# Suffix sums of a stick-breaking group placed two items later in the order of a hybrid decoder step

**Profile.** The page is one execution under the profiler, slowest core; times in us unless marked ns, Lnnn a source line. Parts: engine busy times, 40 slices in busy tenths (PEclk is TensorE's granted clock), DMA queues, the critical chain, the costliest instruction groups (busy, mean ns, idle before and its releaser), DMA issues.

```text
span 932.5 us, 21268 instructions
## 1 busy us (share of the span) xinstructions
PE 892.9 (96%) x8588; PEld 768.7 (82%) x8588; DVE 640.9 (69%) x1083; ACT 452.7 (49%) x771; POOL 62.8 (7%) x95
## 2 busy tenths in 40 slices
PE   5999999997999999898999999999999999999998
PEld 5999899997887667566655789988998899889986
DVE  5563377636756773765564662789988888988796
ACT  6422636312241376775562533463575456535751
POOL 0000112114500000000000000100110000000000
PEclk9999999999999999999999999999999999999999
DMA  8542787771200677548997704896889622543343
GB/s 270 181 136 69 160 200 199 242 137 57 84 6 2 216 249 269 188 157 290 308 388 258 263 7 137 212 277 181 243 211 254 196 91 92 177 138 92 130 145 144
DMA packets 73163, 164.47 MB, mean 176 GB/s; under 512 B 5918, under 2 KB 32126, under 8 KB 70890
## 3 DMA queue, kind: packets, MB, share of 16 engines
q1 hardware_dynamic: 59370, 124.26, 38.8%
q0 software_dynamic: 13696, 38.85, 17.6%
HBM read 156.55 MB, written 40.10 MB: 211 GB/s over the span
## 4 chain that ended last, share of the span: by engine, by line
PE 81%; DVE 10%; DMA 3%; ACT 3%; issue 2%; SPq 0%; DVEq 0%; ACTq 0%
PE PS L960 16%; PE PS L961 15%; PE PS L962 15%; PE PS L1152 7%; PE PS L1315 3%; PE PS L1387 2%; PE PS L1337 2%; PE PS L993 2%; PE PS L1423 2%; DMA Wraw<-tau 1%; PE PS L1275 1%; PE PS L1301 1%; PE PS L1627 1%; PE PS L1628 1%; PE PS L1292 1%
## 5 line engine op out<-in xcount | busy, mean ns | idle before, releaser
L961 PE MATMUL PS<-WL,U 128*128 128x512 f32 x224 | 87.5, 391 | 0.0
L960 PE MATMUL PS<-WH,U 128*128 128x512 f32 x224 | 87.5, 390 | 0.0
L2025 ACT ACTIVATE WH<-Wraw 128x1024 fp32r<-128x1024 f32 x56 | 58.0, 1055 | 50.0 <-PE PS L962 17.3
L2912 DVE TENSOR_TENSOR WL<-Wraw,WH 128x1024 fp32r<-128x1024 f32 x56 | 66.9, 1219 | 7.0 <-ACT WH L2025 7.0
L1152 PE MATMUL PS<-AR 64*64 64x64 f32 x1912 | 61.7, 219 | 6.4 <-issue 3.0
L1152 PEld LDWEIGHTS PS<-AR 64*64 64x64 f32 x1912 | 58.6, 135 | 9.7 <-issue 5.8
L960 PE MATMUL PS<-WR,HR 128*128 128x384 f32 (+1 forms) x184 | 63.7, 346 | 0.8 <-issue 0.8
L960 PE MATMUL PS<-h2H,WH 128*128 128x288 f32 x208 | 61.4, 295 | 0.9 <-DVE rc L3034 0.9
L961 PE MATMUL PS<-h2L,WH 128*128 128x288 f32 x208 | 61.2, 294 | 0.0
L962 PE MATMUL PS<-h2H,WL 128*128 128x288 f32 x208 | 61.2, 294 | 0.0
L1315 PE MATMUL PS<-cst,AR 128*128 128x128 f32 x384 | 54.6, 285 | 6.0 <-ACT W L1913 5.6
(11 more groups left out here) (436 smaller groups left out, 2307.8 us busy)
## 6 DMA issues: line engine op xcount, KB each, us to landing
AR<-in_cache_kv SPq DMA_DIRECT2D x120, 384.0 KB, 4.8
tau<-in_w_mlp_down POOLq DMA_DIRECT2D x24, 1024.0 KB, 9.3
Wraw<-tau SPq DMA_DIRECT2D x16, 1024.0 KB, 4.8
Wraw<-in_w_mlp_up SPq DMA_DIRECT2D x14, 1024.0 KB, 5.6
Wraw<-in_w_mlp_down SPq DMA_DIRECT2D x12, 1024.0 KB, 5.2
W<-in_w_in SPq DMA_DIRECT2D x6, 1536.0 KB, 9.7
QK<-in_cache_kv SPq DMA_DIRECT2D x8, 384.0 KB, 5.8
AR<-in_x_prompt SPq DMA_DIRECT2D x4, 512.0 KB, 7.1
```

What stands on the lines that cost most here:

```text
L960: mm(out, lH, rH, start=start, stop=False, skip_group_check=skip)
L961: mm(out, lH, rL, start=False, stop=False, skip_group_check=skip)
L2025: f(piece_half(WH, r, d, h), piece_half(Wraw, r, d, h), ACT.Copy).then_inc(w_hi, 1)
L2912: tt(piece_half(WL, r, d, h), piece_half(Wraw, r, d, h), piece_half(WH, r, d, h).bitcast(F32), SUB).then_inc(w_lo, 1)
```

**Timings so far.**

- median of 3 runs: 932.86 us (932.66 to 936.63)
- the profiled execution: 934.18 us, its span 932.5 us
- TensorE busy (matmul): 892.9 us, 96%
- VectorE busy: 640.9 us, 69%
- ScalarE busy: 452.7 us, 49%
- chain that ended last: TensorE 81%, VectorE 10%, DMA 3%, ScalarE 3%, issue 2%

**Reference program.**

```python
z = jnp.einsum('bqhd,bkhd->bhqk', qb, k).astype(jnp.float32) * scale
m = k_pos[None, :] < pb[:, None]
log_keep = jnp.where(m, jax.nn.log_sigmoid(-z), 0.0)
cum = jnp.cumsum(log_keep, axis=-1)
log_a = jax.nn.log_sigmoid(z) + cum[..., -1:] - cum
att = jnp.where(m, jnp.exp(log_a), 0.0)
```

**Modification.** In the list that all engines follow, `Q0` moves from between `K26` and `K27` to behind `Ay16`, ahead of `X0`. Only VectorE has work under `Q`, so only VectorE's order changes: `take_scores(8)` (under `K27`) and the copy of unit 14's result (under `Ay16`) now come before the four operations of `stick_scores(0)`.

```diff
-            K24 N0 S0 Ap15 Ay15 P0 M0 As16 K25 Ap16 K26 Q0 K27 Ay16 X0 K28 X1 K29 As17 K30 Ap17 Ay17 K31 As18 X2 K32
+            K24 N0 S0 Ap15 Ay15 P0 M0 As16 K25 Ap16 K26 K27 Ay16 Q0 X0 K28 X1 K29 As17 K30 Ap17 Ay17 K31 As18 X2 K32
```

**After the run.** New time over old: 1.0022, so close to no change.

| | before | after |
|---|---|---|
| median | 932.86 us (930.61 to 936.63, 21 runs) | 935.28 us (932.2 to 939.45, 21 runs) |
| ratio, 95% interval | | 1.0022 (1.0011 to 1.0032) |
| the profiled execution | 934.18 us, span 932.5 us | 935.37 us, span 933.7 us |
| TensorE, VectorE, ScalarE busy | 892.9, 640.9, 452.7 us | 893.8, 641.2, 451.9 us |
| chain that ended last | TensorE 81%, VectorE 10%, ScalarE 3% | TensorE 80%, VectorE 12%, ScalarE 3% |

The account below looks back on a forecast made before the run. TensorE limits the whole span, but waits run through VectorE from 382 to 396 and 406 to 414 us. Of 2.8 us delay 0.4 stays, TensorE's 0.67 us gain is lost again: 932.9 + 0.4 = 933.3 us, range 931.6 to 935.4.

Parts of the forecast that it names:

- unit 16's scans would start 2.8 us later: On VectorE, the scans would begin at 399.0 us instead of 396.2, behind the sums running from 393.8 to 399.0.
- TensorE's gain of 0.67 us at the page's scores: TensorE's 0.67 us wait to 396.13 us would go, as VectorE empties the scores first, then be lost again later.
- about 0.4 us would stay: Delay left of 2.8 us after unit 17's front, passing through unit 17's scans to the next page's scores, where TensorE waits.
- the two gaps: Around unit 17's front: VectorE idle 0.99 us ahead of it, and 1.4 us before ScalarE took up its result at 404.18.
- The strongest way to a slower end: No slack absorbs the 2.8 us, and the low clock of 396 to 400 us lasts another stretch, about 2 us: 937.7 us.
- The way to a faster end: TensorE keeps the 0.67 us gained at the page's scores and the clock recovers sooner: about 931.5 us.

**Why the prediction was right on the side and low on the size.**

The main cause: put behind the scores of the next page, the suffix sums leave VectorE idle for 2.71 us until those scores exist, in a stretch where VectorE, with ScalarE's softplus between its passes, sets the end; 2.1 us of it reach the end of the stretch, and nothing behind takes them up. The stretch is measured on VectorE, from the scale of attention unit 15 (near 389 us) to the emptying of page 10's scores (near 411 us). The kernel before took 22.07 us for it in the trace in which TensorE's clock was as early back as in the changed kernel's (23.68 us in another, in which it stayed low for longer), the changed one 24.15 and 24.19 us in two traces. The medians, 932.9 and 935.3 us, and 933.3 and 935.7 us when both were run again, lie 2.4 us apart; against 29 more runs of the kernel before beside the second pair, 933.7 us, it is 2.0 us. With the first 3.7 us of the sums back in the wait the stretch took 21.7 us and the kernel 932.9 us; with 3.9 us more work put into the sums at their new place, all 3.9 us arrived in the stretch and the kernel took 940.2 us.

Point by point, 933.3 us with a range to 935.4 us had been forecast, and 935.28 us came:

- VectorE would stand idle until the scores were made, and unit 16's scans would start 2.8 us later. Right: idle for 2.71 us, and the scans 2.86 and 2.90 us later. With ScalarE's work in its present order the scores could come no earlier, since ScalarE copies the turned keys only behind the softplus of unit 16. The chain of waits of the kernel after, from 386 us, runs along it (start, us, engine, tile, line):

```profile
386.90 0.85 ACT W L1893
...
388.53 0.59 ACT W L1913
389.12 0.04 issue
389.16 0.66 PE PS L1315 x4
389.81 0.62 PE PS L1337 x16
...
390.57 0.29 DVE W L2693
```

- The sums' own input had been ready since 383.2 us in the trace of the kernel after (the end of ScalarE's softplus, L1918), and VectorE, idle from 387.9 to 390.57 us, did not start them. The Trainium skill says in "TensorE: Matmul & The Clock Gate", section "Architectural detail: the array is 16× 32×32, not 1× 128×128", that ScalarE's and VectorE's queues are strictly first in, first out; the trace agrees, with the 2.71 us.
- TensorE's gain of 0.67 us at the page's scores would be lost in its later waits for VectorE. Right: it waited 1.37 and 1.22 us at the next two, and none and 0.80 us in the first trace of the kernel before.
- Of the 2.8 us about 0.4 us would stay, since VectorE had been idle for 0.99 us ahead of unit 17's front, its next work behind those scans, and ScalarE had been busy elsewhere for 1.4 us behind it. This is the step that failed, by its size: the two gaps were counted as 2.4 us of slack, 0.8 us of it was there, and 2.1 us stay. Both gaps had been read from one trace, in which TensorE ran from 396 to 400 us at 0.53 of its clock, nearly all the time at the lower of its two levels, 1.2 of 2.4 GHz, and so made the scores of unit 17 late. In a second trace of the same kernel the clock in that stretch was 1.00, the first gap was gone, and the second was 0.8 us (the front ended at 401.4, ScalarE took it up at 402.22). 2.9 - 0.8 = 2.1 us is what the traces show. The 0.4 us agreed with the first pair of traces (0.47 us) only because the two did not have the same clock, and 935.28 us lay inside the range, by 0.1 us, through the width of the range and not through the sum.
- The strongest way to a slower end was said to be that nothing takes the 2.8 us up and the clock stays low longer, 937.7 us. Of its first half 2.1 of the 2.8 us came; of its second half the changed kernel showed the opposite, a clock of 1.00 and 0.96 from 396 to 400 us in its two traces. The way to a faster end, 931.5 us, counted on such a clock; it came, but the kernel before has it too, at 1.00 in its second trace, so it is no gain of the change.

In both traces of the kernel before, TensorE was idle for more than half of the time before its clock fell: 1.76 and 1.77 of 4 us busy from 388 to 392 us, the clock being 0.62 and 0.57 in the next 4 us. What the engine did in that time does not settle it: in the run with 3.9 us more work in the sums TensorE was busy for the same 1.76 us from 388 to 392 us, and its clock stayed at 1.00 until 400 us. What differed between the two traces of the kernel before was how soon the clock rose again: it was at 0.50 from 393 to 399 us in the one and from 393 to 395 us in the other, and no run here shows why. The mistake in the prediction was to count a slack that the low clock had made as if the kernel had it. The Trainium skill, in "TensorE: Matmul & The Clock Gate", section "Part 1: The HAM clock gate (the "warmup" mystery)", says that the number of matmuls run at the low clock varies from run to run of one kernel and that no model should be fitted to one count; the two traces agree, with 0.53 against 1.00 in the same stretch.

What stays open: how often the kernel before runs this stretch with the long low clock, and whether the order of the work bears on that. Two traces of it show one of each kind, two of the changed kernel show none; this is too little to say. The medians fit a cost of 2.1 us in most runs.

**What to carry to other kernels.**

Work that fills an engine's wait for another engine can be free where it stands, as 3.7 us of these sums were; before moving it behind what the engine waits for, look whether the awaited result can come any earlier, and if it cannot, the wait is the price where that engine sets the end (2.1 of 2.71 us here). Slack read from a trace is worth no more than the state of that trace: where the granted clock is low in the stretch that makes the slack, take a second trace before counting on it. And two kernels should be compared start by start along an engine whose order is the same in both, since the spans alone mixed three differences here, 2.1 us ahead, 0.47 and 2.8 us behind.

**What the runs showed of the hardware that had not been expected.**

The same kernel, on the same data, took 23.68 us and 22.07 us for the same stretch of about 23 us, with the clock at 0.53 and at 1.00 from 396 to 400 us: 1.6 us, three quarters of the effect that was to be measured. Outside the changed stretch the larger steps between traces lay at two places, which the change does not touch: between 212 and 256 us up to 3 us, gained in one pair and partly given back at once; and at the entry to the MLP, near 657 us, where the clock was 0.70 in one trace of the changed kernel and 1.00 in the other.
